# Hybrid attention and mixture-of-experts layer: gate/up in one pass over the weights, the down product one expert later, and a re-ordered stream of weight pieces

## What was changed

- Gate/up of an item is one pass: for each of the eight row blocks k, quads first, then both pairs, so that a piece is free as soon as its own two blocks are done.
- The down product of item i-1 runs after gate/up of item i, in the same turn of the loop; the stream of pieces has the two down pieces of item s-1 behind the four gate/up pieces of item s. `actT` has two buffers, `esel`, `idx` and `gate` six.
- `h2` is one row tile outside the ring instead of four in slot 7, and the accumulator rows are written tile by tile behind it. Slot 7 becomes place 2 of the stream, and its load is issued when the projections end.
- Router products of tiles 0 and 1, and their top-4 work on VectorE, come ahead of the last output projections; the rest is routed a tile at a time.
- TensorE has new waits: `quads_ready` before the quads' down product and `quad_read` before gate/up.

```diff
-ORDER = [0, 1, 4, 5, 2, 3, 6, 7, 8]
+ORDER = [0, 1, 7, 4, 5, 2, 3, 6, 8]
...
-        h2 = part(ring[:, 7, :], NT, D)
+        h2 = big[:, 9216:10240]
...
-        actT = part(big[:, 5120:6144], 4, 2, P)
+        actT = [part(big[:, o:o + 1024], 4, 2, P) for o in (5120, 10240)]
...
+        STREAM = [(0, j) for j in range(4)]
+        for s in range(1, NE + 1):
+            if s < NE:
+                STREAM += [(s, j) for j in range(4)]
+            STREAM += [(s - 1, j) for j in (4, 5)]
+        place_of = {piece: n for n, piece in enumerate(STREAM)}
...
             sp.wait_ge(proj_done, 24)
             load(1)
+            load(2)
...
-            load(2)
             load(3)
+            load(4)
             sp.wait_ge(op_done, 2 * NT)
-            load(4)
+            load(5)
             sp.wait_ge(op_done, 4 * NT)
-            load(5)
             load(6)
-            sp.wait_ge(gathered, 16)
-            sp.wait_ge(h2_out, 16 * NT)
             load(7)
             sp.wait_ge(acc_out, 16 * NT)
             sp.wait_ge(h2t_done, 2 * NT)
             sp.wait_ge(h2_ready, NT)
+            sp.wait_ge(gathered, 16)
             load(8)
             for n in range(SLOTS, NE * PARTS):
-                i, j = (n - SLOTS) // PARTS, (n - SLOTS) % PARTS
+                i, j = STREAM[n - SLOTS]
                 if j < 4:
                     sp.wait_ge(gu_free, 4 * i + j + 1)
                 else:
                     sp.wait_ge(down_free, 2 * i + j - 3)
...
             for t in range(NT):
                 act.wait_ge(x1_ready, 2 * NT + 2 * (t + 1))
-                nc.scalar.activation(h2[:, t, :], xres[:, t, :], ACT.Square,
+                if t > 0:
+                    act.wait_ge(h2_out, 16 * t)
+                nc.scalar.activation(h2, xres[:, t, :], ACT.Square,
                                      accum_out=ssq[:, 12 + t:13 + t]).then_inc(ss1, 1)
...
-                act.dma_start(h2_rows[t * P:(t + 1) * P, :], h2[:, t, :]).then_inc(h2_out, 16)
+                act.dma_start(h2_rows[t * P:(t + 1) * P, :], h2).then_inc(h2_out, 16)
+                act.dma_start(acc_rows[t * P:(t + 1) * P, :], xres[:, t, :]).then_inc(acc_out, 16)
...
             act.wait_ge(gathered, 16)
-            for t in range(NT):
-                act.dma_start(acc_rows[t * P:(t + 1) * P, :], xres[:, t, :]).then_inc(acc_out, 16)
...
             for t in range(NT):
                 read_op(8 + 2 * t)
-                read_op(9 + 2 * t)
                 if t >= 1:
                     read_h2t(t - 1)
+                if t == 3:
+                    route((0, 1))
+                read_op(9 + 2 * t)
+                if t == NT - 1:
+                    read_h2t(t)
                 norm_1(t)
-            read_h2t(NT - 1)
-            route((0, 1))
-            route((2, 3))
+            route((2,))
+            route((3,))
...
+            for i in range(NE + 1):
+                if i < NE:
+                    flags[i] = dve.value_load(more_sb[0:1, i:i + 1], min_val=0, max_val=1)
+                    pair_read(i)
...
+                    pair_act(i)
+                    with dve.If(flags[i]):
+                        quad_act(i)
...
+                    if i + 2 < NE:
+                        read_idx(idx[(i + 2) % 6], i + 3)
+                    if i + 1 < NE:
+                        read_xt(i + 1, (i + 1) % 2)
+                if i > 0:
+                    dve.wait_ge(down_free, 2 * i - 1)
+                    if i > 1:
+                        dve.wait_ge(scattered, (i - 1) * 16)
+                    with dve.If(flags[i - 1]):
+                        quad_y(i - 1, (i - 1) % 6)
+                    with dve.Else():
+                        dve.sem_inc(quad_read, 1)
+                    dve.wait_ge(down_free, 2 * i)
+                    pair_y((i - 1) % 6)
...
             for t in range(NT):
                 project_out(8 + 2 * t)
-                project_out(9 + 2 * t)
                 if t == 0:
                     sum_squares(1)
                 if t > 0:
                     transpose_h2(t - 1)
-                if t > 1:
-                    router(t - 2)
+                if t == NT - 1:
+                    router(1)
+                project_out(9 + 2 * t)
+                if t == NT - 2:
+                    router(0)
...
+            def gate_up(i, x, quads):
...
                 for k in range(KD):
                     w = gu_tile(slot_of(i, k // 2))
+                    if k % 2 == 0:
+                        await_part(i, k // 2)
+                    for f in range(quads):
+                        for q in range(4):
+                            nc.tensor.matmul(quad_bank[f][q * QUAD:(q + 1) * QUAD, :],
+                                             x[:, k, PAIR + f * QUAD:PAIR + (f + 1) * QUAD],
+                                             w[:, k % 2, q * 512:(q + 1) * 512], start=False, stop=(k == KD - 1))
+                    for p in range(2):
+                        for h in range(2):
+                            q = 2 * p + h
+                            last = nc.tensor.matmul(sc_bank[p][h * PAIR:(h + 1) * PAIR, :], x[:, k, 0:PAIR],
+                                                    w[:, k % 2, q * 512:(q + 1) * 512], start=False, stop=(k == KD - 1))
+                    if k % 2 == 1:
+                        last.then_inc(gu_free, 1)
...
+            for i in range(NE + 1):
...
+                    pe.wait_ge(xt_ready, i + 1)
+                    if i > 1:
+                        pe.wait_ge(quad_read, i - 1)
+                    by_flags(i, lambda: gate_up(i, xgT[i % 2], 0), lambda n: gate_up(i, xgT[i % 2], n))
                     if i + 2 < NE:
                         pe.wait_ge(sel_ready, i + 3)
                         pe.wait_ge(idx_ready, i + 2)
                         slot_rows()
+                if i > 0:
+                    down_first(i - 1)
+                if i < NE:
+                    pe.wait_ge(rows_ready, i * 2 + 1)
+                    turn_pair(0)
+                if i + 1 < NE:
+                    pe.wait_ge(gu_used, 2 * i + 2)
+                    transpose_x(i + 1)
+                if i > 0:
+                    await_part(i - 1, 5)
+                    if i < NE:
+                        pe.wait_ge(quads_ready, i + 1)
+                    by_flags(i - 1, pe.nop, lambda n: [quad_down(i - 1, f) for f in range(n)])
+                    pair_down(i - 1, 2, 0).then_inc(down_free, 1)
+                    pair_down(i - 1, 2, 1)
+                if i < NE:
+                    pe.wait_ge(rows_ready, i * 2 + 2)
+                    with pe.If(flags[i][0]):
+                        turn_quads(i)
...
+                    turn_pair(1)
+                if i > 0:
+                    pair_down(i - 1, 3, 0)
+                    pair_down(i - 1, 3, 1).then_inc(down_free, 1)
```

More of the change, by code:

```diff
@@ L108, in hybrid_layer @@
         ident3b = big[0:3 * NE, 8992:9008].bitcast(BF16)
-        esel = [big[0:3 * NE, 9008 + 32 * j:9040 + 32 * j].bitcast(BF16) for j in range(4)]
+        esel = [big[0:3 * NE, 9008 + 32 * j:9040 + 32 * j].bitcast(BF16) for j in range(6)]
         ordcmp = part(big[:, 6144:7168], NE, NE)
         itemcmp = part(big[:, 9216:9216 + NX * NE], NX, NE)
-        itemcmp2 = part(big[:, 9792:9792 + NX * NE], NX, NE)
+        itemcmp2 = part(big[:, 9728:9728 + NX * NE], NX, NE)
         w_r = part(big[:, 10368:10624], KD, NE)
@@ L178, in hybrid_layer @@
         rank0 = sb("rank0", [P, NE * NT])
-        idx = [sb(f"idx{j}", [BLK, 1], I32) for j in range(4)]
-        gate = [sb(f"gate{j}", [BLK, 1]) for j in range(4)]
+        idx = [sb(f"idx{j}", [BLK, 1], I32) for j in range(6)]
+        gate = [sb(f"gate{j}", [BLK, 1]) for j in range(6)]
         bank = [ctx.enter_context(nc.psum_tensor(f"bank{i}", [P, 512], F32)) for i in range(8)]
@@ L385, in _ @@
                     sp.wait_ge(down_free, 2 * i + j - 3)
[L386 removed]
+                at, part_at = STREAM[n]
+                if at < FIXED:
+                    load(n)
+                    continue
+                if (at, part_at) == (FIXED, 0):
                     sp.wait_ge(order_ready, 1)
[L388 to L390 removed]
+                if part_at in (0, 4):
+                    e = sp.value_load(item_e[0:1, at:at + 1], min_val=0, max_val=NE - 1)
+                load(n, e)
             sp.wait_ge(items_ready, 1)
@@ L730, in _ @@
             act.wait_ge(count_ready, 1)
-            for i in range(NE):
+            flags = [None] * NE
+            for i in range(NE + 1):
                 if i == FIXED:
                     act.wait_ge(order_ready, 1)
[L734 to L748, removed]
-                if i > 0:
[L750 to L757, removed]
@@ new lines, in _ @@
+                if i < NE:
+                    flags[i] = act.value_load(more_sb[0:1, i:i + 1], min_val=0, max_val=1)
+                    sigmoid(i, 0)
+                    sigmoid(i, 1)
+                    with act.If(flags[i]):
+                        quad_sigmoid(i)
```

(192 more changed lines are left out.)

114 lines of the change are left out of this document (47 added, 67 removed).

## The computation

```python
# x (1, 512, 1024); 32 experts, top 4; w_gate_up (32, 1024, 2048), w_down (32, 1024, 1024); float32
h = rmsnorm(x, attn_norm_g); proj = h @ w_in              # q, k, v of two head groups, forget gate
y_a = rmsnorm(forgetting_attention(...), fox_out_g)
y_b = rmsnorm(stick_breaking_attention(...), sb_out_g)
x = x + concat(y_a, y_b) @ w_out
h2 = rmsnorm(x, ffn_norm_g)
logits = h2 @ w_router + b_router; top 4 of 32; gates = softmax of the 4
# for every expert e, on the rows routed to it:
gu = xb @ w_gate_up[e] + b_gate_up[e]
gate = min(gu[:, 0::2], 7); up = clip(gu[:, 1::2], -7, 7)
act = gate * sigmoid(1.702 * gate) * (up + 1)
x[rows] += gates * (act @ w_down[e] + b_down[e])
out = rmsnorm(x, final_norm_g)
```

## The kernel as it stood

| | before |
|---|---|
| profiled execution | 1438.05 us |
| its span | 1436.2 us |
| TensorE (PE) busy | 1311.2 us, 91% |
| VectorE (DVE) busy | 470.3 us, 33% |
| ScalarE (ACT) busy | 261.3 us, 18% |
| GpSimd (POOL) busy | 135.9 us, 9% |
| queue q1 (the weights and other direct loads) | 424.88 MB, 73.0% of 16 engines' span |
| HBM rate over the span | 317 GB/s |
| mean granted TensorE clock | 0.960 |
| chain that ended last | PE 69%, DMA 26% |

### One profiled run, no edit

The page is one execution under the profiler, slowest core; times in us unless marked ns, Lnnn a source line. Parts: engine busy times, 40 slices in busy tenths (PEclk is TensorE's granted clock), DMA queues, the critical chain, the costliest instruction groups (busy, mean ns, idle before and its releaser), DMA issues.

```text
span 1436.2 us, 18998 instructions
## 1 busy us (share of the span) xinstructions
PE 1311.2 (91%) x6926; PEld 517.4 (36%) x6926; DVE 470.3 (33%) x1292; ACT 261.3 (18%) x598; POOL 135.9 (9%) x182
## 2 busy tenths in 40 slices
PE   7999997988799999979898979989898989998983
PEld 4445545555233333323232323333232323232321
DVE  2024446536532332313232322223231323232212
ACT  2034445331010111101010101011010101010102
POOL 1000000045010001000000101010100000010100
PEclk9999998999799999999999999999999999999997
DMA  8131111045799999999999999999999999999993
GB/s 294 58 118 59 59 59 59 1 157 231 262 414 384 400 394 393 407 396 403 396 402 401 395 396 392 406 395 406 401 394 400 391 390 404 402 395 399 394 368 130
DMA packets 57277, 452.67 MB, mean 315 GB/s; under 512 B 10089, under 2 KB 10089, under 8 KB 24145
## 3 DMA queue, kind: packets, MB, share of 16 engines
q1 hardware_dynamic: 47360, 424.88, 73.0%
q0 software_dynamic: 6176, 16.79, 4.9%
q10 hardware_dynamic: 3600, 9.07, 1.7%
HBM read 438.24 MB, written 16.79 MB: 317 GB/s over the span
## 4 chain that ended last, share of the span: by engine, by line
PE 69%; DMA 26%; DVE 2%; ACT 1%; issue 1%; SPq 0%; POOLq 0%; DVEq 0%; ACTq 0%
DMA ring<-in_w_gate_up_dram 24%; PE bank L1464 22%; PE bank L1511 9%; PE bank L1488 8%; PE bank L1264 8%; PE bank L1346 4%; PE bank L1261 4%; PE bank L1526 4%; PE bank L1424 2%; PE bank L1284 1%; PE bank L1321 1%; PE bank L1303 1%; PE bank L1454 1%; PE bank L1494 1%; DMA h_rows<-ring 1%
## 5 line engine op out<-in xcount | busy, mean ns | idle before, releaser
L1464 PE MATMUL bank<-ring,big 128*64 128x512 f32 x2048 | 484.0, 617 | 63.4 <-DMA ring<-in_w_gate_up_dram 60.7
L1464 PEld LDWEIGHTS bank<-ring,big 128*64 128x64 f32 x2048 | 144.8, 140 | 343.2 <-issue 250.8
L1511 PE MATMUL bank<-ring,big 128*64 128x512 f32 x1024 | 235.5, 597 | 0.0
L1124 DVE TENSOR_SCALAR big<-bank 128x256 f32<-128x256 f32 x64 | 27.2, 425 | 366.4 <-PE bank L1464 366.4
L1488 PE MATMUL bank<-ring,big 128*32 128x512 f32 x1024 | 118.7, 618 | 0.0
L1264 PE MATMUL bank<-ring 128*128 128x512 f32 x256 | 112.6, 597 | 0.0
L1511 PEld LDWEIGHTS bank<-ring,big 128*64 128x64 f32 x1024 | 68.7, 136 | 121.0 <-issue 114.2
L704 ACT ACTIVATE big<-big 128x256 f32<-128x256 f32 x64 | 26.7, 417 | 364.0 <-DVE big L1124 364.0
L462 POOL TENSOR_TENSOR pausing<-onesrow 1x1 f32<-1x1 f32 x65 | 12.8, 197 | 845.7 <-PE bank L1424 569.1
L1160 DVE TENSOR_SCALAR big<-bank,gate 64x512 f32<-64x512 f32 x32 | 24.1, 752 | 178.6 <-PE bank L1511 178.3
L712 ACT COPY big<-bank 128x256 f32<-128x256 f32 x64 | 24.2, 377 | 281.7 <-PE bank L1494 281.7
(11 more groups left out here) (198 smaller groups left out, 1081.1 us busy)
## 6 DMA issues: line engine op xcount, KB each, us to landing
ring<-in_w_gate_up_dram SPq DMA_DIRECT2D x128, 2048.0 KB, 27.0
ring<-in_w_down_dram SPq DMA_DIRECT2D x64, 2048.0 KB, 25.5
ring<-in_w_in_dram SPq DMA_DIRECT2D x6, 2048.0 KB, 14.4
ring<-in_w_out_dram SPq DMA_DIRECT2D x2, 2048.0 KB, 8.1
ring<-in_x_dram SPq DMA_DIRECT2D x4, 512.0 KB, 6.0
ring<-negc_rows ACTq DMA_DIRECT2D x1, 2048.0 KB, 7.3
h_rows<-ring ACTq DMA_DIRECT2D x4, 512.0 KB, 4.2
acc_rows<-ring ACTq DMA_DIRECT2D x4, 512.0 KB, 10.5
```

The lines of the kernel that those rows point to most:

```text
L1464: last = nc.tensor.matmul(sc_bank[p][h * PAIR:(h + 1) * PAIR, :], x[:, k, 0:PAIR], w[:, k % 2, q * 512:(q + 1) * 512], start=False, stop=( ...
L1511: last = nc.tensor.matmul(down_bank[half * PAIR:(half + 1) * PAIR, :], actT[:, q // 2, jj, (q % 2) * PAIR:(q % 2 + 1) * PAIR], w[:, q % 2, ...
```

## Expected

The prediction took the weight stream to bound the expert stage. A stream 10 us ahead at the head plus 7 us at the tail gave 17 us off 1437.75, about 1421 us, range 1408 to 1441.

## Timing with the edit

The edit cost 11.7% of the run time.

The changed kernel takes 1605.68 us (median of 4 runs, 1601.99 to 1607.45), the kernel before 1437.65 us in the same runs: a ratio of 1.1167, 95% interval 1.1151 to 1.1184. It is 168 us slower.

A forecast was written before the change was run, and what follows sets the result against it.

The forecast's parts named there:

- The expert stage is bound by the weight stream: Expert stage, mid-stream: DMA engines full (share 1.01, 403 GB/s), no bytes removed, so one pass and later down product gain nothing.
- The way to the other side: Expert stage: new VectorE waits of 3 us an item, 96 us against 60 slack; ends near 1457 us; chance of slower 0.11.
- The stream would run 10 us ahead: Head: one more 2 MB piece and 2 MB of accumulator rows use idle DMA room, 5.2 us per 2.1 MB; about 10 us.
- The tail: After the last piece: only down products should follow, saving 14 us, or nothing if pieces land close together; 7 us taken.

## Review

### Why the prediction failed

The main cause of the slowdown is the form of the branch that the change puts around gate/up on TensorE. The kernel took 1605.7 us instead of 1437.7; with the choice of the copy written into the program, and its work, order and waits as they were, it took 1449.5 us, so the branches, with the loads of their flags, cost 156 of the 168 us. The loads are some 0.9 us an item and stood in the kernel before too, where taking both out gained nothing (1437.6 us). The same form of branch put alone into the kernel before took that from 1437.7 to 1545.3 us. TensorE's program now holds gate/up of every item three times, for no, one and two quads. An item without quads jumps over two copies, one with a single quad over the two-quad copy. The first jump took 3.4 to 8.1 us in all 17 such items, the second over 6 us in 8 of 14, and meanwhile TensorE ran out of work: 132 us idle before the first product of gate/up.

Point by point, against what the prediction said:

- *"The expert stage is bound by the weight stream ... one pass instead of two and the later down product gain nothing in mid-stream."* This is the step that failed. It was true of the kernel before, and it was carried over to the changed one by adding up products alone. The program that chooses the products had a cost of its own, some 167 us of long branches in 32 items, well over the 60 us for which TensorE waited for weights. The stream then no longer set the pace: 340 GB/s between 900 and 1000 us instead of 403. The diff showed the three copies; the prediction put the cost of the branches over them at nothing, without a reason.
- *The way to the other side: new waits for VectorE, TensorE sets the pace, 1457 us.* That TensorE would set the pace came true, the reason didn't. With the branches gone and all of these waits kept, the wait for VectorE's last read of the quads is 13.9 us in 15 items, 0.9 us each. The 3 us an item that this way assumed were not there.
- *The stream would run 10 us ahead.* It was 5 us ahead at the start of the expert stage and then fell behind. Without branches in both kernels, the eleventh piece landed at 396.2 us against 401.2, the 28th at 506.3 against 497.1, and the last of the 192 at 1414.0 against 1402.5, 11.5 us late (landings as the traces record them): about the whole of the 11.9 us measured between the two. Most of the loss is early, where the loads wait for slots that TensorE frees: the DMA share was 0.79 between 400 and 425 us and 0.77 between 450 and 475, where the kernel before has 1.02 and 0.96; between 500 and 600 us both are at 1.01. Several things there make TensorE free slots later, and no run separates them. Its first gate/up product started at 373.3 us instead of 369.5, as the first gathered rows came later. Behind item 0 it waited 2.4 us for VectorE, where the old order had a down product to do, and its mean clock in the window was 0.86 instead of 1.00. Going between quads and pairs took some 2 us in each of items 0 and 2 (an estimate, 8 x 0.25 us, from the figures below). And the order itself frees fewer: when gate/up of item 3 begins, the old order has freed all 18 pieces of items 0 to 2, the new one 16, since the two down pieces of item 2 are still to be used. Two pieces are 4.2 MB, some 10 us at 403 GB/s, more than the one piece gained.
- *The tail, 7 us shorter, or nothing if the last pieces land together.* Nothing was saved. Without branches in both, the last down product ended 10.3 us behind the landing of the last piece (1414.0 to 1424.3), against 10.4 us before (1402.5 to 1412.9). The reason isn't the one that the prediction gave: the last five pieces of gate/up and of the down products landed 5 to 6 us apart. It is for the most part a fault of the changed program. Its slots follow the new order of the pieces, but its waits still count by the old one, so each gate/up block waits for the piece two places behind its own. The last block had its weights at 1393.2 us and started at 1404.2. Gate/up of the last item took 20.4 us; one without quads and without a wait took 13.9 us in the same run. So some 6 us of the tail are due to this (an estimate; no run put the waits right). In mid-stream the same waits, most of the 32 us for which TensorE waited for DMA, cost nothing that shows, as the DMA engines were full there: a share of 1.01 and 401 GB/s between 900 and 1000 us. In the changed kernel with its branches no gate/up product waited for weights at all.
- *Not in the prediction at all:* going from quads to pairs and back in each of the eight row blocks. 8 quad and 8 pair products took 1.00 + 1.87 us; kept apart they take 0.88 and 1.74 us (7.04 and 13.95 us for 64). With the quads ahead of the pairs inside the three copies the kernel took 1573.3 us, 32 us less. It counts where TensorE sets the pace, and so mostly because of the branches; most of it is part of the 156 us and isn't to be added to them.

The changed kernel also had a lower granted clock, 0.919 in the mean against 0.960, and 71 us more of busy time. After a gap of 7.6 us the four bias products took 1.06 us, where after one of 4.0 us they took 0.62, and the first eight pair products 2.95 us, where the next eight took 1.94. The granted clock was 0.50 between 967 and 969 us: TensorE was for a while at the lower of its two levels (1.2 and 2.4 GHz). Without the branches the mean is 0.972 and 54 of the 71 us are gone, the back-and-forth being still there. The longer gaps are thus paid twice, once as idle time and once as slower products behind it.

The time of a branch goes with what it jumps over, though not with that alone. Not taken it took 0.07 us, and taken over one quad's body in the kernel before mostly 0.2 to 0.3 us, at times 2 to 6 us. Over two copies, or over the two-quad copy, it took mostly 4 to 7 us; over the shortest copy, the one without quads, never more than 0.32 us. And the instruction queue moved more: 97 packets before, 140 after, 57 with TensorE's branches taken out of either. The Trainium skill, "Runtime: NRT & Kernel Launch", section "Instruction fetch mechanics", says that instructions come in blocks of 16 KiB which are fetched ahead in sequence, and that a taken branch whose target isn't in the current window of two pages (such blocks) "forces a DMA fetch of the target page before execution can continue". The trace agrees as far as it goes: packets of 16.4 KB, more of them with longer jumps, and the same jump over the two-quad copy at 0.43 us in some items and at 6.5 us in others. That the long ones are such fetches, and that the program's place in the blocks decides between the two, is argued; no run moved the code alone. Another page of the Trainium skill, "Advanced Engine Details and Errata", section "Control Flow Timing", puts a compare-and-branch at about 108 ns; here the ones not taken took 60 to 90 ns, somewhat less, and the taken ones 0.2 to 8.1 us, more.

### What to carry to other kernels

Price a runtime branch by the code that it jumps over and by what the engine has queued when it comes to it: a body repeated for each case turned a skip of 0.2 us into one of 6 us, while short optional bodies within common straight code kept most jumps short. Compare the slack of the engine that isn't the bottleneck with all that a rewrite adds to its program, branches and changes of shape too, before taking the bottleneck as unchanged. When the order of a stream changes, change everything that counts by it: slots and loads were moved here and the waits were not, and each gate/up block waits two pieces too long. A row in which a product waits for weights that it doesn't read is the sign of it. And a product moved one step later keeps its weights in their slots one step longer: count the pieces held in a ring of nine slots before counting the one loaded early.

### What the runs showed of the hardware

- A compare-and-branch of TensorE's sequencer took 0.06 to 0.09 us when not taken. When taken it took mostly either 0.2 to 0.45 us or several us, up to 8.1. With optional bodies of one quad in the changed kernel the long ones were mostly 3.3 to 4.5 us, over whole copies mostly 4 to 7 us; the jump over the shortest copy was never long.
- A load of a flag into a register by TensorE's sequencer took 0.30 us.
- The profile doesn't list a branch as a wait. It shows as "issue" before the next product, and only asking for the branch's own line gives its duration.
- Products that change between 32 and 64 columns of weights every eight took 2.87 us for 8 + 8, against 2.62 us when they were kept apart in runs of 64.
